# Up stage of a transformer block as rounded products of split operands

## What was changed

The U chunks are split as the others are, so 16 chunks from G0 on share four pairs of split buffers (`LATE_SPLIT`; until now 12 chunks over three pairs). The turned attention output is split too: ScalarE writes its high half, VectorE the low half. The up stage uses `half_product`, three rounded products for each of its 16 slices. In the order, the splits of U come from ("split", 16) on, those of O and the sigmoids later than before. The load of `x_own` moves to another place and behind `valued`, and the last W chunk waits for the third O chunk instead of the second.

```diff
-SPLIT = [n for n, (kind, _) in enumerate(CHUNKS) if kind not in "UW"]
+SPLIT = [n for n, (kind, _) in enumerate(CHUNKS) if kind != "W"]
+LATE_SPLIT = [1, 3, 0, 1, 3, 0, 1, 3, 2, 0, 1, 3, 2, 0, 1, 3]
...
-    return (1, 3, 0)[(SPLIT.index(n) - LATE) % 3]
+    return LATE_SPLIT[n - LATE]
...
-    ("split", 15), ("turn_w", 3, 1), ("gate", 5), ("gate_out", 2), ("split", 16), ("attend", 3), ("turn_o", 0), ("gate", 6),
-    ("head_norm",), ("sigmoid", 0), ("sigmoid", 1), ("split_high", _O), ("gate", 7), ("gate_out", 3), ("turn_o", 1),
-    ("sigmoid", 2), ("sigmoid", 3), ("split_high", _O + 1), ("up", 0), ("split_low", _O), ("up", 1), ("split_low", _O + 1), ("merge", 0),
-    ("split_high", _O + 2), ("up", 2), ("turn_m", 0), ("merge", 1), ("low_m", 0), ("turn_m", 1), ("low_m", 1), ("up", 3),
-    ("split_low", _O + 2), ("merge", 2), ("merge", 3), ("out", 0, None, 0, 2), ("turn_m", 2), ("low_m", 2),
-    ("out", 0, None, 2, 4), ("turn_m", 3), ("low_m", 3), ("out", 1, None, 0, 2),
+    ("split", 15), ("turn_w", 3, 1), ("gate", 5), ("gate_out", 2), ("split", 16), ("split_high", _U), ("attend", 3), ("turn_o", 0), ("gate", 6),
+    ("head_norm",), ("split_low", _U), ("split_high", _U + 1), ("gate", 7), ("gate_out", 3), ("split_low", _U + 1), ("turn_o", 1),
+    ("split", _U + 2), ("split_high", _U + 3), ("up", 0), ("sigmoid", 0), ("sigmoid", 1), ("up", 1),
+    ("split_high", _O), ("merge", 0), ("split_low", _U + 3), ("up", 2), ("sigmoid", 2), ("sigmoid", 3), ("turn_m", 0), ("low_m", 0),
+    ("merge", 1), ("split_low", _O), ("split_high", _O + 1), ("up", 3), ("turn_m", 1), ("low_m", 1),
+    ("split_high", _O + 2),
+    ("out", 0, None, 0, 2), ("split_low", _O + 1), ("merge", 2), ("merge", 3),
+    ("out", 0, None, 2, 4), ("turn_m", 2), ("low_m", 2), ("split_low", _O + 2), ("turn_m", 3), ("low_m", 3), ("out", 1, None, 0, 2),
     ("out", 1, None, 2, 4), ("split_high", _O + 3), ("split_low", _O + 3), ("residual", 0), ("residual", 1), ("out", 2, 0, 0, 4),
...
-    oT = at("oT", 152, [P, KT, P])
+    oT = at("oT", 152, [P, 2, KT, P], F32R)
-    x_own = at("x_own", 156, [P, D])
+    x_own = at("x_own", 164, [P, D])
...
-            eng.wait_ge(S["turned"], 6)
-            eng.dma_start(x_own[:, :], x_rows[0]).then_inc(S["x_own_in"], 16)
             for n in range(NUMBER["U", 2], NUMBER["O", 3]):
                 load(n)
             eng.wait_ge(S["valued"], DIFF_HEADS)
+            eng.dma_start(x_own[:, :], x_rows[0]).then_inc(S["x_own_in"], 16)
...
-            used_wait(eng, S, NUMBER["O", 1])
+            used_wait(eng, S, NUMBER["O", 2])
             load(NUMBER["W", PH - 1])
...
                 elif step == "up":
...
-                    eng.wait_ge(w_in[raw_slot(n)], raw_loads(n))
-                    eng.wait_ge(S["oT_out"], c % 2 + 1)
+                    eng.wait_ge(S["w_lo"], n + 1)
+                    eng.wait_ge(S["oT_lo"], c % 2 + 1)
...
-                    for k in range(HALF):
-                        last = nc.tensor.matmul(bank[:, 2 + c, :], oT[:, HALF * (c % 2) + k, :], wide(raw[raw_slot(n)], k),
-                                                start=k == 0, stop=k == HALF - 1)
-                    last.then_inc(S["up_sum"], 1)
+                    half_product(bank[:, 2 + c, :], [lambda k, i=i: oT[:, i, k, :] for i in range(2)], n, True,
+                                 True).then_inc(S["up_sum"], 1)
...
+                    if n == NUMBER["U", 0]:
+                        eng.wait_ge(S["scored"], DIFF_HEADS)
...
-                    copy(oT[:, 4 * b:4 * b + 4, :].rearrange("p k t -> p (k t)"), bank[:, b, :], "oT_out")
+                    copy(oT[:, 0, 4 * b:4 * b + 4, :].rearrange("p k t -> p (k t)"), bank[:, b, :], "oT_hi")
...
+                elif step == "turn_o":
+                    b = a[0]
+                    eng.wait_ge(S["oT_hi"], b + 1)
+                    minus(oT[:, 1, 4 * b:4 * b + 4, :], bank[:, b, :].rearrange("p (k t) -> p k t", k=4),
+                          oT[:, 0, 4 * b:4 * b + 4, :], "oT_lo")
```

More of the change, by code:

```diff
@@ L118 @@
 FRONT += [("value", _s, _kh) for _s in range(NEAR, SLOTS) for _kh in range(2)]
-_O = NUMBER["O", 0]
+_U, _O = NUMBER["U", 0], NUMBER["O", 0]
 FRONT += [
@@ L336, in build_program @@
         "swa_t_out",
-        "k_hi", "q_hi", "exped", "t_out", "head_std", "sig_done", "oT_out", "mT_hi", "x1_squared", "std2", "x_ps", "x2T_out",
+        "k_hi", "q_hi", "exped", "t_out", "head_std", "sig_done", "oT_hi", "oT_lo", "mT_hi", "x1_squared", "std2", "x_ps", "x2T_out",
         "q2T_out", "keys_out",
```

## The program it belongs to

```python
ya = sliding_window_sink_attention(qa, ka, va, sinks) @ w_up_a          # (1024, 512) @ (512, 1024)
yb = differential_attention(qb, kb, vb, diff_lambda, g) @ w_up_b        # (1024, 512) @ (512, 1024)
merged = gates[:, :, 0] * ya + gates[:, :, 1] * yb
x = x + merged @ w_out
xn2 = rms_norm(x, norm_ffn_g)
x = x + peer_ffn(xn2, ...)       # query product, top 16 experts of 16384 for each of 8 heads, rows of u and v
return rms_norm(x, norm_final_g)
```

## Baseline

| | before |
|---|---|
| time, median of 3 runs | 618.19 us (617.49 to 645.31) |
| time of the profiled execution | 617.72 us |
| its span on the slowest core (core 7) | 615.9 us |
| spans of the 8 cores | 612.5 to 615.9 us |
| PE, DVE, ACT, POOL busy on core 7 | 81%, 57%, 32%, 21% |
| chain that ended last | DMA 45%, PE 41%, DVE 7% |
| its largest lines | DMA of expert rows 43%, their products 12% |

### Its profile

The page is one execution under the profiler, slowest core; times in us unless marked ns, Lnnn a source line. Parts: engine busy times, 40 slices in busy tenths (PEclk is TensorE's granted clock), DMA queues, the critical chain, the costliest instruction groups (busy, mean ns, idle before and its releaser), DMA issues.

```text
span 615.9 us, 5305 instructions; the slowest of 8 cores (612.5 to 615.9 us)
## 1 busy us (share of the span) xinstructions
PE 498.6 (81%) x1756; PEld 297.0 (48%) x1756; DVE 350.2 (57%) x829; ACT 196.5 (32%) x392; POOL 130.4 (21%) x138
## 2 busy tenths in 40 slices
PE   8999999999999996867657875688667766777884
PEld 6887878778849992323222322233223322323331
DVE  5825452669774789655655556546646564434443
ACT  4488633367733423311211211121131121111123
POOL 0400000000000334523332332223322333222300
PEclk9999999999999997989888798778977988787899
DMA  8989622249999899999999999999999999999993
GB/s 224 340 273 314 209 90 81 69 163 313 331 316 334 255 330 336 343 344 343 325 341 344 338 339 340 319 338 337 335 337 338 339 341 341 339 330 341 341 334 120
DMA packets 28683, 182.69 MB, mean 297 GB/s; under 512 B 3568, under 2 KB 4080, under 8 KB 8048
## 3 DMA queue, kind: packets, MB, share of 16 engines
q0 software_dynamic: 18576, 134.23, 64.3%
q1 hardware_dynamic: 9936, 47.86, 23.9%
q10 hardware_dynamic: 144, 0.26, 0.1%
HBM read 181.81 MB, written 0.52 MB: 296 GB/s over the span
## 4 chain that ended last, share of the span: by engine, by line
DMA 45%; PE 41%; DVE 7%; issue 3%; ACT 3%; SPq 1%; POOL 0%; POOLq 0%; ACTq 0%
DMA expert_rows<-experts,expert 43%; PE banks L763 12%; PE banks L198 6%; PE banks L200 6%; PE banks L199 6%; PE banks L499 4%; DVE expert_rows L1261 3%; PE banks L685 2%; DMA w_raw<-weights 2%; PE banks L480 1%; PE banks L653 1%; PE banks L634 1%; DVE scores_diff L1114 1%; DVE w_lo L975 1%; ACT diag L944 1%
## 5 line engine op out<-in xcount | busy, mean ns | idle before, releaser
L763 PE MATMUL banks<-expert_rows,diag 128*128 128x512 f32 x512 | 272.9, 695 | 106.7 <-ACT diag L944 106.7
L1261 DVE CUSTOM_DVE_ANT_0 expert_rows<-expert_rows,banks 128x1024 f32<-128x1024 f32 x128 | 155.5, 1219 | 162.7 <-DMA expert_rows<-experts,expert 162.4
L763 PEld LDWEIGHTS banks<-expert_rows,diag 128*128 128x128 f32 x512 | 111.3, 223 | 267.6 <-issue 134.0
L463 POOL DMA_INDIRECT expert_rows<-experts,expert x127 | 121.2, 954 | 435.0 <-PE banks L763 232.1
L938 ACT ACTIVATE act<-hidden,rstd_sb 128x4 f32<-128x4 f32 (+2 forms) x39 | 11.6, 296 | 230.9 <-DVE hidden L1261 230.9
L944 ACT ACTIVATE diag<-ident_sb,act_w 128x128 f32<-128x128 f32 x128 | 42.0, 391 | 73.3 <-DVE act_w L1266 71.6
L975 DVE TENSOR_TENSOR w_lo<-w_raw,w_hi 128x2048 fp32r<-128x2048 f32 (+2 forms) x23 | 48.4, 2105 | 25.1 <-ACT w_hi L773 24.8
L198 PE MATMUL banks<-w_hi,xT 128*128 128x512 f32 (+1 forms) x127 | 49.5, 389 | 1.0 <-DVE w_lo L975 0.8
L200 PE MATMUL banks<-w_hi,xT 128*128 128x512 f32 (+1 forms) x127 | 47.9, 377 | 0.0
L199 PE MATMUL banks<-w_lo,xT 128*128 128x512 f32 (+1 forms) x127 | 47.8, 376 | 0.0
L773 ACT ACTIVATE w_hi<-w_raw 128x2048 fp32r<-128x2048 f32 (+2 forms) x23 | 40.5, 1761 | 5.2 <-PE banks L200 2.1
(11 more groups left out here) (206 smaller groups left out, 447.5 us busy)
## 6 DMA issues: line engine op xcount, KB each, us to landing
w_raw<-weights SPq DMA_DIRECT2D x32, 1024.0 KB, 10.1
x_raw<-x_rows SPq DMA_DIRECT2D x8, 512.0 KB, 13.9
x_gained<-x_near SPq DMA_DIRECT2D x8, 256.0 KB, 9.6
x_gained<-x_far SPq DMA_DIRECT2D x4, 512.0 KB, 13.7
expert_rows<-experts,expert POOLq DMA_INDIRECT x127, 26.9
gate_bias_sb<-gate_bias SPq DMA_DIRECT2D x1, 1024.0 KB, 6.5
subkeysT<-subkeys SPq DMA_DIRECT2D x1, 1024.0 KB, 12.4
w_raw<-first_weights SPq DMA_DIRECT2D x2, 256.0 KB, 5.5
```

Source lines behind the costliest of these rows:

```text
L463: eng.indirect_dma_start(rows[j % ROWS][:, :], None, experts, bass.IndirectOffsetOnAxis(expert[:, j:j + 1], 0)).then_inc(row_in[j % ROWS], 16)
L763: last = nc.tensor.matmul(bank[:, 2 + b, :], diag[j % DIAGS][:, :], rows[j % ROWS][:, D + b * 512:D + (b + 1) * 512], start=False, stop=j ...
L1261: nc.vector.tensor_tensor_reduce(out=u, in0=u, in1=x_ps, scale=1.0, scalar=0.0, op0=ALU.mult, op1=ALU.add, accum_out=hidden[:, j:j + 1]).t ...
```

## Measured

New time over old: 1.0045, so close to no change.

| | before | with the change |
|---|---|---|
| time, median | 618.36 us (11 runs) | 621.46 us (11 runs) |
| ratio to before, 95% interval | | 1.0045 (1.0034 to 1.0057) |
| time of the profiled execution | 617.72 us | 621.43 us |
| its span on the slowest core (core 7 in both) | 615.9 us | 619.6 us |
| first expert row issued, core 7 | 202.10 us | 204.95 us |

A forecast was written before the change was run, and what follows sets the result against it. The prediction took VectorE to become the limit in 160:190, needing some 30.2 us of 30. Despite 2.7 us saved on TensorE, the sum was about 3.3 us later for the first query and rows: 621.3 us, range 617 to 624.5.

The forecast's parts named there:

- the rounded products save 2.7 us of TensorE's time: Up stage: 16 FP32 products, 13.74 us, become 48 rounded ones at 0.23 us, 11.0 us in all, 2.7 us less.
- the low halves of O0 to O2 would stand ahead of the low half of the last quarter of the merged rows: VectorE's queue before the third out chunk: last merged low half near 190.9 instead of 187.2 us, chunk 192.3 instead of 188.9.
- The term: Delay from VectorE's queue in the out stage: about 3.3 us later for the first query, expert rows starting as much later.
- VectorE runs out of slack and becomes the limit: 160:190: VectorE, busy 19.7 us, gains 9.2 us of low halves and 1.3 us for attention output, needing some 30.2 of 30.
- ScalarE has room for four high halves: Up stage: ScalarE can take its four added high halves; no time was given for them.
- the end moves with the first expert row: After the dense front: rows start about 3.3 us later, weights still finish near 204 us, DMA gap in 200:210 grows equally.
- The way to the other side: Strongest rival: low halves fit into gaps, TensorE stays the limit, 2.7 us come off, 615.5 us; no separate chance given.

## Review

### Why the forecast came near, and which of its steps failed

The main cause of the 0.45% is this. To multiply the four U chunks (the weights of the up stage) as rounded products, ScalarE must make their high halves and VectorE their low halves, ahead of and during the up stage, which is when they split O0 and O1, the first weights of the out stage, in the kernel before. The splits of O then fall behind the first merges (VectorE's sums of the gated up products) and, on VectorE, in between the others, and there TensorE waits for them. The out stage starts hardly earlier (0.3 us, by its third product), and the second half of its second chunk only at 190.3 us, so the first expert row is issued 2.73 us later, counted from ScalarE's first copy of the turned attention output (a lag of 41.9 instead of 39.2 us), and the rest of the kernel with it. Two runs, both at full TensorE clock, show it. With nearly all splitting of U taken out but this order kept, the lag was 40.8 us; with the same work left out and the splits of O and the sigmoids moved ahead it was 37.9 us. So this order costs 2.9 us and the added work another 1.1 us, where the rounded products without either are 1.25 us ahead of the kernel before. The two cannot be had apart at will: put back into that better order, ScalarE's high halves of U alone gave a lag of 41.3 us (on the one core whose clock stayed up) and VectorE's low halves of U alone 40.4 to 40.5 us, both above the 39.2 us of the kernel before.

Point by point:

- That the rounded products save 2.7 us of TensorE's time (16 FP32 products of 13.7 us in all against 48 of 0.23 us) was read rightly, and the last up product started at 181.46 us, with the stage forecast to end near 181.5. Not all of it counts: with FP32 products and everything else of the change, the lag was 1.37 us longer than with the change, so half of the saving was hidden behind waits.
- That the low halves of O0 to O2 would stand ahead of the low half of the last quarter of the merged rows was right, and carried the forecast: this low half was to come at about 190.9 us and ended at 190.1 us (189.72 + 0.41); the products of the third chunk of O were to start near 192.3 us and started at 191.74 us. The term was 3.3 us; measured were 2.7 us in the lag. (Added to the 618.2 us of the kernel before, 3.3 us give 621.5 us, not the 621.3 us of the forecast.)
- That VectorE runs out of slack and becomes the limit, because it would need 30.2 us of 30, is the step that failed as a cause. It was busy 27.7 us of 30. VectorE does end TensorE's gaps, but the sum of its work is not why: with the low halves of U left out, 8.5 us of that work, the third merge came only 0.17 us sooner and the kernel was no faster (ratio 1.0062), while VectorE waited 3.6 us for a sigmoid. (TensorE's clock fell in that run too, at the out products, but the third merge does not wait for those.) A sum of busy time over 30 us doesn't tell a limit; the place in the queue does.
- That ScalarE has room for four high halves was wrong. I had looked at its share over the whole stage. It went from 5.25 to 9.97 us in 170:180, exactly where the sigmoids and the high halves of O queue behind those of U. Put back alone into the kernel with the splits of U out and those of O moved ahead, its high halves cost 3.4 us of lag, on the one core with a full clock.
- That the end moves with the first expert row held: lag +2.73 us, time +2.1 to +3.5 us, DMA share in 200:210 from 0.70 to 0.42 on core 7. That the moved loads are harmless held too: made alone in the kernel before, they gave a ratio of 1.0006.
- The way to the other side, in which the low halves fit into gaps, TensorE stays the limit and the time is 615.5 us, did not come about: TensorE stood still 3.4 us in 170:190 (0.99 + 2.40), where it had no gap before.

So the time, 621.46 us against 621.3 us forecast, came out near because the walk through the order was sound, with a term 0.6 us too large, and not because of the reason given for it. What stays open is the size of the order's share in the change itself: with all work kept, another order of the low halves took 1.4 us off the lag on six cores, but no gain in time is shown (1.0038 against 1.0045). The order that gave 37.9 us was not run with the whole splitting of U in place, so whether any order makes the rounded products pay is not known either.

### What to carry to other kernels

When work moves from TensorE to the engines that feed it, lay out their queues in the order of the program over the stretch between TensorE's stages, and ask for each item what stands ahead of it; a sum of busy time passes over a queue of three subtractions in the wrong place. Test "engine X is the limit" by leaving X's added work out: if the time stays, look at what X then waits for, and at the granted clock before reading the time. And measure a stage by a lag between two events of one core, which here agreed within 0.1 us between all cores of a kernel whose clock stayed up, where whole times scattered by microseconds.

### What the runs showed of the hardware

In four of these kernels TensorE lost its full clock for some microseconds, in or behind gaps that other engines opened. With VectorE's low halves of U left out, its last up product started at 179.53 us on core 7, the next real work was two transposes, and after 1.76 us of idle time the out products went to half speed; the granted clock of 180:190 was 0.83 on all eight cores:

```profile
179.53 0.39 PE L203 MATMUL banks<-w_hi,oT 128*128 128x512 f32 x1
180.10 0.44 PE L482 MATMUL banks<-ident_sb,merged 128*128 128x128 f32 x2 [0.18 <-DVE merged L1175]
182.30 0.50 PE L201 MATMUL banks<-w_hi,mergedT 128*128 128x512 f32 x1 [1.76 <-DVE w_lo L978]
182.63 0.49 PE L202 MATMUL banks<-w_lo,mergedT 128*128 128x512 f32 x1
182.92 0.63 PE L203 MATMUL banks<-w_hi,mergedT 128*128 128x512 f32 x1
183.35 0.63 PE L201 MATMUL banks<-w_hi,mergedT 128*128 128x512 f32 x1
```

The step between products goes from 0.23 to 0.43 us, which is the lower of the two levels, 1.2 instead of 2.4 GHz. With all work kept and only the order of the low halves changed, two cores of eight fell (41.6 us of lag, six others 40.5) behind gaps of 1.0 and 0.62 us that all eight had: a cost of 1.1 us on some cores and none on others. With the splits of U out, those of O moved ahead and VectorE's low halves of U put back, three of eight fell after a gap of 1.9 us (42.0 us of lag, five others 40.4 to 40.5). With ScalarE's high halves put back instead, after a gap of 3.73 us, seven of eight fell, and lost 1.5 to 2.7 us. And with the splits of U out and the order of the change, a gap of 1.20 us on all eight cores cost none of them the clock. The Trainium skill, in "TensorE: Matmul & The Clock Gate", Part 1, says that the monitor which grants the clock runs freely and does not start with the kernel, so that where it acts against the program's own time varies. The two, three and seven cores of eight that fell with the same gaps as the others agree with it; no run here shows that it is the reason.

The change itself, with gaps of up to 0.90 us, kept the full clock on all eight cores. So a kernel with less work in the way can lose to one with more: with VectorE's low halves of U left out, the low half of the third quarter of the merged rows came 0.6 us later after the start of the lag than with the change (188.51 - 163.76 against 187.18 - 163.03), though the merge before it came 0.17 us sooner.
